# First part of a hybrid RG-LRU and chunk-attention layer: whole-sequence stages or 512-token tiles woven with attention

**Profile.** The page is one execution under the profiler, slowest core; times in us unless marked ns, Lnnn a source line. Parts: engine busy times, 40 slices in busy tenths (PEclk is TensorE's granted clock), DMA queues, the critical chain, the costliest instruction groups (busy, mean ns, idle before and its releaser), DMA issues.

```text
span 971.9 us, 12574 instructions; the slowest of 8 cores (967.2 to 971.9 us)
## 1 busy us (share of the span) xinstructions
PE 830.7 (85%) x4416; PEld 361.4 (37%) x4416; DVE 525.9 (54%) x548; ACT 433.3 (45%) x543; POOL 196.8 (20%) x153
## 2 busy tenths in 40 slices
PE   0043997796797999989979999999999999999994
PEld 0021443342342333334434444444444444444442
DVE  0008104666653546445768888888888872122224
ACT  0078135453464666625774454545454541211111
POOL 1010001332324000000004545443434330000000
PEclk9996998898887999989999999999999999999997
DMA  9958095274608500045904554532333105024333
GB/s 246 216 79 125 1 141 88 44 109 66 87 11 163 87 1 1 2 130 181 263 33 66 76 74 67 76 44 35 44 44 44 23 1 173 1 87 107 106 91 130
DMA packets 52109, 81.74 MB, mean 84 GB/s; under 512 B 5328, under 2 KB 26192, under 8 KB 51024
## 3 DMA queue, kind: packets, MB, share of 16 engines
q0 software_dynamic: 30736, 38.84, 28.0%
q1 hardware_dynamic: 21312, 42.10, 14.5%
HBM read 102.97 MB, written 16.78 MB: 123 GB/s over the span
## 4 chain that ended last, share of the span: by engine, by line
PE 76%; DVE 7%; ACT 5%; issue 5%; SPq 3%; DMA 3%; DVEq 0%; ACTq 0%; POOLq 0%
PE psum L537 30%; PE psum L553 16%; PE psum L438 8%; PE psum L517 6%; PE psum L489 4%; SPq L269 3%; PE psum L487 3%; DVE t_acc L784 3%; PE psum L502 2%; ACT hy L596 2%; DMA prm<-fcb 2%; ACT pbuf L649 1%; PE psum L432 1%; PE psum L505 1%; DMA wring<-ada_w 1%
## 5 line engine op out<-in xcount | busy, mean ns | idle before, releaser
L537 PE MATMUL psum<-h,uring 128*128 128x512 bf16 x1408 | 305.7, 380 | 5.6 <-DVE cacc L839 5.0
L537 PEld LDWEIGHTS psum<-h,uring 128*128 128x128 bf16 x1408 | 137.9, 98 | 173.2 <-issue 8.4
L401 POOL TENSOR_TENSOR gbuf<-cacc,cacc 128x1024 bf16<-128x1024 f32 x44 | 103.8, 2359 | 293.9 <-DVE cacc L839 249.2
L553 PE MATMUL psum<-gbuf,wdn 128*128 128x512 bf16 x704 | 157.0, 379 | 0.0
L835 DVE SCALAR_TENSOR_TENSOR cacc<-psum,prm,cacc 128x1023 f32<-128x1023 f32 x88 | 112.7, 1281 | 49.9 <-ACT cacc L676 48.7
L676 ACT ACTIVATE cacc<-psum,prm 128x1024 f32<-128x1024 f32 x88 | 105.8, 1202 | 70.8 <-PE psum L537 70.8
L438 PE MATMUL psum<-hy,wring 128*128 128x512 bf16 x512 | 123.3, 404 | 14.0 <-ACT hy L596 11.8
L839 DVE SCALAR_TENSOR_TENSOR cacc<-psum,prm,cacc 128x1022 f32<-128x1022 f32 x88 | 112.5, 1278 | 4.6
L553 PEld LDWEIGHTS psum<-gbuf,wdn 128*128 128x128 bf16 x704 | 68.9, 98 | 83.1
L649 ACT ACTIVATE pbuf<-psum 128x1024 bf16<-128x1024 f32 (+1 forms) x112 | 76.3, 703 | 42.3 <-PE psum L489 40.6
L852 DVE SCALAR_TENSOR_TENSOR xd<-psum,prm,xd 128x512 f32<-128x512 f32 x32 | 24.0, 751 | 116.6 <-PE psum L553 116.6
(11 more groups left out here) (99 smaller groups left out, 749.2 us busy)
## 6 DMA issues: line engine op xcount, KB each, us to landing
uring<-w_up POOLq DMA_DIRECT2D x44, 256.0 KB, 4.4
xfull<-xT SPq DMA_DIRECT2D x8, 1024.0 KB, 19.9
aring<-ada_w POOLq DMA_DIRECT2D x8, 1024.0 KB, 10.9
x2r<-xT SPq DMA_DIRECT2D x32, 256.0 KB, 6.2
x_mem<-x2r SPq DMA_DIRECT2D x32, 256.0 KB, 4.6
xd<-x_mem SPq DMA_DIRECT2D x32, 256.0 KB, 5.5
outT<-xd SPq DMA_DIRECT2D x32, 256.0 KB, 2.3
wdn<-w_down POOLq DMA_DIRECT2D x22, 256.0 KB, 5.3
```

The source lines that it names most:

```text
L401: h.tensor_tensor(gbuf[f][:, half(hf)], cacc[k % 2][:], cacc[2 + k % 2][:], ALU.mult).then_inc(SEM["gprod"], 1)
L537: ins = h.matmul(bank(b0 + t), uring[k % NU][:, kc, :], h2[:, kc, tok(2 * hf + t)], start=kc == 0, stop=kc == 7)
L553: ins = h.matmul(bank(DOWN_BANK[n % 4]), wdn[kc][:, m * 128:(m + 1) * 128], gbuf[kc][:, tok(t)], start=kc == 0, stop=kc == NFC - 1)
```

**Starting point.**

| | us |
|---|---|
| time, median of 3 runs | 974.97 |
| lowest and highest | 973.79 and 975.66 |
| time of the profiled execution | 973.41 |
| its span on the slowest core | 971.9 |
| spans of the eight cores | 967.2 to 971.9 |
| PE busy | 830.7 |
| DVE busy | 525.9 |
| ACT busy | 433.3 |
| POOL busy | 196.8 |

**Computes.**

```python
# D=1024, S=2048, D_RNN=D_ATT=512, 8 heads of 64, chunks of 64 frames, look-back of 8 chunks
mod = silu(c) @ ada_w + ada_b                        # shifts, scales and gates of both halves
h = modulate(rmsnorm(x, norm1_g), sh1, sc1)
xr, gr, q, k, v = split(h @ w_in)                    # 5 x 512 columns
xc = causal_dwconv(xr, conv_w, conv_b)               # width 4
r, i = sigmoid(xc @ wa + ba), sigmoid(xc @ wx + bx)  # block-diagonal
a = exp(8 * r * log_sigmoid(lam))
h_t = a_t * h_(t-1) + sqrt(1 - a_t^2) * (i * xc)_t   # scan over the sequence
y_rnn = h * gelu(gr)
s = q @ k_band / 8 + rel_bias[clip(distance, -128, 128)]   # band of 9 chunks
y_att = softmax(s) @ v_band
x = x + g1 * (concat(y_rnn, y_att) @ w_out)
h = modulate(rmsnorm(x, norm2_g), sh2, sc2)
ug, uv = split(causal_dwconv(h @ w_up, width 3))     # 2 x 2816 columns
x = x + g2 * ((silu(ug) * uv) @ w_down)
return rmsnorm(x, final_g)
```

**Patch.** Everything ahead of the up projection is arranged anew. The tokens are cut into four tiles of 512. Tile 0 alone is loaded, normalised and projected to q, k and v ahead of attention (`PRE`). Then 56 slots follow (`BATCH`), each with two key blocks of one head pair and one query tile: the scores of the slot into banks 0 to 3, right behind them the values of the slot before into banks 4 and 5, and behind both the slot's projection groups (`FILL`), which use banks 6 and 7 in turn. The groups are xr of the tile in attention, q, k and v of the next one, and in the last 16 slots output groups of the tiles that are done; 17 output groups are left behind the slots (`POST`). The gates and the gr groups of a tile stand behind slots 3, 14, 30 and 46, and the recurrence of a tile is spread over the slots after them.

The bias matmul is gone: key blocks 3 to 7 have the part within 128 tokens multiplied after the exponential by a table of exponentials on DVE, relative to the far bias, which cancels in the softmax. The reciprocal on DVE has become a logarithm and an exponential on ACT, the square root likewise, and the tables of ACT's functions are loaded by hand. The convolution reads PSUM. Inputs are laid out in memory by the pieces in which they are loaded, the small parameters in one piece that is loaded first, and the modulation weights of the first half come in eight pieces of 256 columns. The up and down projections keep their form; buffers lie elsewhere, and each half of the up projection waits for its tiles of h2 alone.

```diff
-STEPS = []
-for c_ in range(4):
-    for qt_ in range(4):
-        js_ = [4] + [j for j in (0, 1, 2, 3, 5, 6, 7) if 4 * qt_ - 4 + j >= 0]
-        STEPS += [(c_, qt_, i, j, len(js_)) for i, j in enumerate(js_)]
-CHUNKS = {0: (0, 1), 1: (0, 3), 2: (0, 5), 3: (0, 7), 4: (0, 7), 5: (2, 7), 6: (4, 7), 7: (6, 7)}
-LAG = 3
+BATCH = []
+for a_ in range(4):
+    for c_ in range(4):
+        BATCH += [(a_, c_, js) for js in (((4, 5), (6, 7)) if a_ == 0 else ((4, 3), (5, 2), (6, 1), (7, 0)))]
+NB = len(BATCH)
+CHUNKS = {0: (0, 1), 1: (0, 3), 2: (0, 5), 3: (0, 7), 4: (0, 7), 5: (2, 7), 6: (4, 7), 7: (6, 7)}
...
+PRE = [(kind, i, 0) for kind in ("q", "k", "v") for i in range(4)] + [("sum1", 0, 1)]
+GATE_AFTER = {3: 0, 14: 1, 30: 2, 46: 3}
+FILL = {s: [] for s in range(NB)}
+for s_, kinds in enumerate((("xr0", "xr1"), ("xr2", "xr3"), ("q0", "q1"), ("q2", "q3"), ("k0", "k1"), ("k2", "k3", "sum1"), ("v0", "v1"), ("v2", "v3"))):
+    FILL[s_] += kinds
+for first_ in (8, 24):
+    for s_, kinds in enumerate((("xr0", "mod"), ("xr1",), ("xr2",), ("xr3",), ("q0", "q1"), ("q2", "mod"), ("q3",), ("k0", "mod"), ("k1", "k2"),
+                                ("k3", "mod"), ("v0",), ("sum1", "mod"), ("v1", "mod"), ("v2",), ("v3",), ("mod", "mod"))):
+        FILL[first_ + s_] += [k for k in kinds if not (k == "sum1" and first_ == 24)]
+for s_, kinds in enumerate((("xr0",), ("xr1",), ("xr2",), ("xr3",), ("out", "out"), ("out",), ("out",), ("out",), ("out", "out"),
+                            ("out",), ("out",), ("out", "sum2"), ("out", "out"), ("out",), ("out",), ("out",))):
+    FILL[40 + s_] += kinds
...
+ROOTS_ACT = {1: ["decay"], 3: ["root0"], 4: ["root1"]}
+STEPS_DVE = {1: ["ixc0"], 2: ["asq0", "asq1"], 3: ["ixc1"], 5: ["bterm0", "scan0"], 6: ["bterm1", "scan1"], 7: ["scan2", "scan3"]}
+STEPS_POOL = {7: (0, 1), 8: (2, 3)}
+GATE_SLOT = {a: s for s, a in GATE_AFTER.items()}
+SQUARES = {0: (2, (0, 1)), 1: (2, (2, 3)), 2: (2, (4, 5)), 3: (2, (6, 7)),
+           11: (3, (0,)), 12: (3, (1,)), 13: (3, (2,)), 14: (3, (3,)), 15: (3, (4,)), 16: (3, (5,)), 17: (3, (6,)), 18: (3, (7,))}
+PRODUCTS = {6: (2, (0, 1, 2, 3)), 7: (2, (4, 5, 6, 7)), 20: (3, (0, 1)), 21: (3, (2, 3, 4)), 22: (3, (5, 6, 7))}
+SHIFTS = {7: (2, (0, 1, 2, 3)), 8: (2, (4, 5, 6, 7)), 21: (3, (0, 1)), 22: (3, (2, 3, 4)), 23: (3, (5, 6, 7))}
...
+        for i in range(4, 8):
+            h.dma_start(out=mods[i][:], in_=ada_w[i]).then_inc(SEM["d_m%d" % i], 16)
+        h.dma_start(out=w_q[:], in_=w_in[2]).then_inc(SEM["d_q"], 16)
+        for i in range(4):
+            h.dma_start(out=mods[i][:], in_=ada_w[i]).then_inc(SEM["d_m%d" % i], 16)
+        h.dma_start(out=w_k[:], in_=w_in[3]).then_inc(SEM["d_k"], 16)
+        h.dma_start(out=w_v[:], in_=w_in[4]).then_inc(SEM["d_v"], 16)
+        h.dma_start(out=w_xr[:], in_=w_in[0]).then_inc(SEM["d_xr"], 16)
+        h.dma_start(out=wab[:], in_=wa_bd[:, :]).then_inc(SEM["d_g"], 16)
+        h.dma_start(out=w_gr[:], in_=w_in[1]).then_inc(SEM["d_gr"], 16)
+        for k in range(2):
+            modulation_weights(k)
...
-        pe.wait_ge("modd", 12)
-        pe.wait_ge("d_t", 32)
-        pe.wait_ge("mask", 16)
-        for k in range(len(STEPS) + LAG):
-            if k < len(STEPS):
-                c, _, g, q0, n, d0, _, _ = step_geometry(k)
-                qt = STEPS[k][1]
-                sb = (0, 4)[k % 2]
-                pe.wait_ge("exp", k - 1)
-                for e in range(2):
-                    pr = slice(e * 64, (e + 1) * 64)
-                    h.matmul(bank(sb + e, n), ks[pr, c, g * 128:(g + 1) * 128], qs[pr, c, qt * 512 + q0:qt * 512 + q0 + n], start=True, stop=False)
-                for e in range(2):
-                    ins = h.matmul(bank(sb + e, n), ident_bf[:], Etab[:, 2 * c + e, d0:d0 + n], start=False, stop=True)
-                ins.then_inc(SEM["score"], 1)
-            if k >= LAG:
-                b = k - LAG
-                c, _, g, q0, n, _, first, last = step_geometry(b)
-                tile = query_tiles_done(b) - last
-                ob = (2, 6)[tile % 2]
-                pe.wait_ge("exp", b + 1)
-                if first:
-                    pe.wait_ge("yatt", tile - 1)
-                for e in range(2):
-                    pr = slice(e * 64, (e + 1) * 64)
-                    hh = 2 * c + e
-                    h.matmul(psum[pr, ob * 512 + q0:ob * 512 + q0 + n], vt[:, g, hh * 64:(hh + 1) * 64], pbuf[b % 4][:, e, 0:n], start=first, stop=last)
-                for e in range(2):
-                    pr = slice(e * 64, (e + 1) * 64)
-                    ins = h.matmul(psum[pr, ob * 512 + 512 + q0:ob * 512 + 512 + q0 + n], ones_bf[:, 0:64], pbuf[b % 4][:, e, 0:n], start=first, stop=last)
-                ins.then_inc(SEM["pv"], 1)
+        def scores(s):
+            a, c, js = BATCH[s]
+            if begins(s) and c == 0:
+                for k in ("q", "k"):
+                    for i in range(4):
+                        pe.wait_ge(*left((k, i, a)))
+            if s >= 1:
+                pe.wait_ge("exp", EXPS[s - 1])
+            if s - 1 in GATE_AFTER:
+                pe.wait_ge("gate", 8 * GATE_AFTER[s - 1] + 8)
+            for i, j in enumerate(js):
+                q0, n = columns(j)
+                g = 4 * a - 4 + j
+                for e in range(2):
+                    ins = h.matmul(bank(2 * i + e, n), kt[g // 4 % 3][heads(e), c, g % 4 * 128:(g % 4 + 1) * 128], qt[a % 2][heads(e), c, q0:q0 + n], start=True, stop=True)
+            ins.then_inc(SEM["score"], 1)
+        def values(s):
+            a, c, js = BATCH[s]
+            if begins(s):
+                pe.wait_ge("yatt", 4 * a + c)
+                if c == 0:
+                    for i in range(4):
+                        pe.wait_ge(*left(("v", i, a)))
+            pe.wait_ge("exp", EXPS[s])
+            pe.wait_ge("near", NEARS[s])
+            pe.wait_ge("corner", FARS[s])
+            for i, j in enumerate(js):
+                q0, n = columns(j)
+                g = 4 * a - 4 + j
+                first, last = begins(s) and i == 0, ends(s) and i == 1
+                for e in range(2):
+                    hh = 2 * c + e
+                    h.matmul(psum[heads(e), 4 * 512 + q0:4 * 512 + q0 + n], vt[g // 4 % 3][:, g % 4, hh * 64:(hh + 1) * 64], pb[s % 2][:, 2 * i + e, 0:n], start=first, stop=last)
+                for e in range(2):
+                    ins = h.matmul(psum[heads(e), 5 * 512 + q0:5 * 512 + q0 + n], ones_bf[:, 0:64], pb[s % 2][:, 2 * i + e, 0:n], start=first, stop=last)
+            ins.then_inc(SEM["pv"], 1)
+        def gates(a, jj):
+            pe.wait_ge("d_g", 16)
+            if jj:
+                pe.wait_ge("gate", 8 * a + 4)
+            for j in (2 * jj, 2 * jj + 1):
+                pe.wait_ge("conv", 24 * a + 6 * j + 6)
+                for k in range(2):
+                    ins = h.matmul(bank(j % 2 * 2 + k), wab[:, k * 512 + j * 128:k * 512 + (j + 1) * 128], xcb[:, j, :], start=True, stop=True)
+            ins.then_inc(SEM["gmm"], 1)
+        for it in PRE:
+            item(it)
+        pe.wait_ge("modd", 8)
+        pe.wait_ge("rstd1", 1)
+        for s in range(NB):
+            scores(s)
+            if s:
+                values(s - 1)
+            for it in SLOT_ITEMS[s]:
+                item(it)
+            if s in GATE_AFTER:
+                pe.wait_ge("exp", EXPS[s])
+                for jj in range(2):
+                    gates(GATE_AFTER[s], jj)
+                    for it in GATE_ITEMS[s][2 * jj:2 * jj + 2]:
+                        item(it)
+        values(NB - 1)
+        for it in POST[:-1]:
+            item(it)
...
-        for k in range(len(STEPS)):
-            _, _, _, _, n, _, _, _ = step_geometry(k)
-            sb = (0, 4)[k % 2]
-            act.wait_ge("score", k + 1)
-            act.wait_ge("pv", k - 3)
-            h.activation(pbuf[k % 4][:, :, 0:n], psv[:, sb:sb + 2, 0:n], AF.Exp).then_inc(SEM["exp"], 1)
+        def denominator(n):
+            act.wait_ge("pv", sum(ends(b) * 0 + 1 for b in range(NB) if 4 * BATCH[b][0] + BATCH[b][1] <= n))
+            act.wait_ge("yatt", n)
+            h.activation(rden[:], bank(5), AF.Ln).then_inc(SEM["rden"], 1)
+            act.wait_ge("rden", 2 * n + 1)
+            h.activation(rden[:], rden[:], AF.Exp, scale=-1.0).then_inc(SEM["rden"], 1)
...
+        for s in range(NB):
+            a, c, js = BATCH[s]
+            act.wait_ge("score", s + 1)
+            act.wait_ge("pv", s - 1)
+            if one_size(s):
+                n = columns(js[0])[1]
+                h.activation(pb[s % 2][:, :, 0:n], psv[:, 0:4, 0:n], AF.Exp, scale=0.125).then_inc(SEM["exp"], 1)
+            else:
+                for i, j in enumerate(js):
+                    n = columns(j)[1]
+                    h.activation(pb[s % 2][:, 2 * i:2 * i + 2, 0:n], psv[:, 2 * i:2 * i + 2, 0:n], AF.Exp, scale=0.125).then_inc(SEM["exp"], 1)
+            if s and ends(s - 1):
+                denominator(4 * BATCH[s - 1][0] + BATCH[s - 1][1])
```

(238 more changed lines are left out.)

877 lines of the change are left out of this document (430 added, 447 removed).

**Forecast.** TensorE was taken to bound the kernel nearly everywhere. First slot at 78 us plus 343 us of woven work starts the up projection at 421 us instead of 490, 69 us less: 906 us, between 880 and 942.

**Outcome.** The kernel now needs 3.7% more time.

The changed kernel takes 1010.89 us (median; 1009.75 at best) against 974.38 us of the kernel before in the same rounds: a ratio of 1.0369, 95% interval 1.0349 to 1.0389. It is 36 us slower. Ratios go by the runs in which no die was slowed by a lower clock, which on the chip of the first four experiments leaves two of seven runs of the kernel before (979.5 and 979.9 us).

The account below looks back on a forecast made before the run.

Parts of the forecast that it names:

- That the bias matmul goes and the rest of TensorE's work stays: Before the up projection: the bias matmul of every score, 51.5 us, goes; about 315 us of TensorE work is left.
- That the first slot starts at 78 us: Start of the kernel: 16 MB of f32 must load, one tile is normalised beside the loads, first slot at 78 us.
- At that share the slots and the rest take 343 us: First slot to up projection: 285 us of woven TensorE work at 83% busy, as in the projections before, takes 343 us.
- The prediction's strongest reason for a slower outcome: Woven slots: one score bank set, ACT and DVE in one order; at 65% busy 438 us, kernel about 1001; slower 0.09.
- exponentials and the recurrence fit beside it: Woven part: exponentials, 76.3 us before, and the recurrence fit in sum beside TensorE's work.

Follow-up runs that it names:

- the first four experiments: Changed kernel, one chip: multiplication ahead of group on VectorE 949.51 us; 14 piece loads left out 973.72; both 913.62; groups ahead of values on TensorE 961.08.
- six variants of the changed kernel: The four edits run on one chip, and on another: multiplication and normalisation ahead of groups on VectorE, 938.53 us; that with four piece buffers, 904.43 us.

**Why the prediction was wrong.**

The prediction said 906 us, 69 less; measured were 1011, 36 more. Its way was: take the work that TensorE has left, take the share of time in which TensorE was busy in the woven projections of the kernel before, and divide.

The main cause of the outcome is the order of each slot across TensorE and VectorE. VectorE takes the slot's xr group (or output group) before it multiplies the slot's exponentials by the bias table; TensorE puts the values, which need that product, ahead of the next group. So the group, its convolution, the product and the values form a ring without overlap, of 8 to 11 us for each xr group of the last three tiles. TensorE waited 61 us for the product and 21.5 us for the normalisation, which stands behind the group as well. Moving only the multiplication ahead on VectorE took 61 to 66 us off, from 1.0369 to 0.9696 of the time of the kernel before; moving only the group ahead of the values on TensorE took 50 to 55 us off, to 0.9805. With either alone the kernel is faster than the one before.

The second cause is 40.5 us of waits for modulation pieces: with two buffers each piece is asked for about one group ahead, by GpSimd in its own order of work, and the two longest waits, 16.2 and 17.2 us, met other large loads besides (3 MB of residual input, 4 MB of output weights). Without 14 of these loads the kernel took 37 to 42 us less, and 97 to 101 us less with the multiplication moved too. With the multiplication and the normalisation moved, going from two buffers to four took 34 us off with every load done.

Point by point:

- That the bias matmul goes and the rest of TensorE's work stays was right. 285 us of work were forecast for the woven part; where both causes are removed, 283 us are measured. In the changed kernel the same work is 301.5 us, as the clock fell in the idle stretches: a group of eight took 3.59 us in a slot with waits, at a granted clock of 0.52, and 1.90 us in the same slot with the multiplication moved, at 1.00. Over the whole woven part the granted clock was 0.83 against 0.93. The Trainium skill, "TensorE: Matmul & The Clock Gate", section "What's actually happening", gives 1.2 GHz for the idle array and 2.4 GHz for the busy one; these clocks and durations agree. So waiting was paid partly twice.
- That the first slot starts at 78 us, as 16 MB must land first, was 6 us early: 84.1 us. It was not the 16 MB: the q, k and v groups of tile 0 are done at 74.6 us. Behind them stands the sum of squares of the next tile (the last entry of `PRE`), eight matmuls that wait one by one for GpSimd's squares, to 84.1 us. The forecast counted that work and not its wait.
- **The step that failed is "At that share the slots and the rest take 343 us".** The step divides TensorE's 285 us of woven work by 83%, the share in which TensorE was busy in the projection stage of the kernel before. In that stage TensorE meets the recurrence in eight places only, where the matmuls of its gates wait for the convolution (TensorE's waits from 96.6 to 292 us in the kernel before; L466 is those matmuls, L784 the convolution):

```profile
PE psum L466 <- DVE t_xcb L784: 33.8, 8, 7.3
```

These eight waits are all of the 34 us in which TensorE was idle there. In the changed kernel TensorE meets VectorE in every slot. So the share is a property of an order, not of an amount of work. The slots and the rest took 440 us, a share of 69%. With attention ahead of the groups on VectorE and four piece buffers it is 85%, the up projection starts at 416.6 us (forecast: 421), and the kernel takes 904.4 us (forecast: 906). The estimate fits the kernel with its two causes removed, not the one that was asked about, and even there it fits in part by luck: the start was 5.5 us later than forecast and the woven part 10 us shorter, and nothing in the kernel before says that its share had to carry over.

- The prediction's strongest reason for a slower outcome named the coupling of the slots, ACT and DVE serving recurrence, evacuation and attention in one order, and gave 438 us for the woven part and 1001 us for the kernel at a share of 65%. Its second half is the mechanism that came, and its 438 us are nearly the 440 measured, partly because the work itself grew with the low clock. Yet any slower outcome was given a chance of only 9%, though one xr slot could have been followed: group 1.7 us, tap and convolution about 3.5 us, product and values, one after the other, against the 3.2 us that the same slot took with the multiplication moved. The other half of that reason, the single set of score banks, was not the cause: the scores waited for an exponential once, for 2.7 us, and the single set stayed in all six variants of the changed kernel that were run.
- The sum behind "exponentials and the recurrence fit beside it" held, VectorE being busy 48% and ScalarE 44% of the woven part. But a sum doesn't show where one engine's order holds another.
- The late pieces weren't in the prediction. Two buffers, filled by an engine that also does squares, shifts and gate products, could be seen in the changed kernel.

**What to carry to other kernels.**

When work is woven, follow one slot through all in-order queues before trusting a sum: write down for each engine what stands ahead of the instruction that releases the next one, and close the ring. On the engine that serves two streams, the short operation that another engine waits for goes ahead of the long one that nobody waits for yet. A load must be asked for by enough steps ahead to cover both its landing time and the work that stands before it in its issuer's queue.

**What the runs showed of the hardware.**

The multiplication on VectorE is now and then far longer than its usual 0.42 us for 512 elements and 0.28 for 256. Over the 76 of the changed kernel the minimum, median and maximum are 268, 415 and 3168 ns. The longest, of 256 elements, lies in this stretch of its timeline:

```profile
243.31 2.25 POOL L463 TENSOR_SCALAR xn<-xt,prm 128x512 bf16<-128x512 f32 x3
...
244.78 3.17 DVE L1073 TENSOR_TENSOR pb<-pb,etab 128x256 bf16<-128x256 bf16 x1
245.54 2.26 POOL L488 TENSOR_TENSOR y<-y,t_B 128x512 bf16<-128x512 bf16 x2
```

It reads two operands from SBUF and ends at 247.95 us, just after GpSimd's shifts and gate products (to 247.80 us). Ten of the 76 take 0.62 us or more, and beside each of them GpSimd runs squares, shifts or gate products. The Trainium skill, "SBUF — State Buffer", section "SBUF: two separate sides", says that a VectorE operation with two inputs from SBUF and a GpSimd operation that reads SBUF exclude each other on a shared port pair for a whole instruction. This trace agrees in that the multiplication ends only when GpSimd's reading instructions have ended; but here it was held over three of them in a row, of 0.75 to 1.15 us each, and not over one. That the port pair is the cause is not shown by a run of its own: no run here takes the GpSimd work away, so what it costs in all stays open too.
